# Recurrent heads: TensorE makes the scores of two levels one behind the other, then two halves of a projection tile, instead of taking turns

**Profile.** How to read it: one execution, slowest core, us unless ns; L and a number is a source line. 1 busy time by engine, 2 the same in 40 slices (tenths; PEclk the granted TensorE clock), 3 DMA queues, 4 the chain that set the end, 5 groups by cost and what they waited for, 6 DMA issues and landing times. The chain is left out here.

```text
span 3065.6 us, 46238 instructions
## 1 busy us (share of the span) xinstructions
PE 3019.7 (99%) x17676; PEld 2405.9 (78%) x17676; DVE 1562.7 (51%) x2642; ACT 1065.5 (35%) x2222; POOL 1669.5 (54%) x950
## 2 busy tenths in 40 slices
PE   9999999999999999999999999999999999999998
PEld 7888897777776877777778888788777887878886
DVE  4671301344446045454551156354777898777732
ACT  2120202443434144444441122464888223121110
POOL 7676665555545544444348787570000787756664
PEclk9999999999999999999999999999999999999999
DMA  4222322555553432323235545233333222322321
GB/s 166 97 97 99 137 90 97 179 203 194 177 191 143 150 103 73 101 82 101 97 112 218 203 172 172 90 105 111 129 134 129 100 94 78 104 85 98 99 97 55
DMA packets 110860, 380.24 MB, mean 124 GB/s; under 512 B 12976, under 2 KB 15280, under 8 KB 110512
## 3 DMA queue, kind: packets, MB, share of 16 engines
q1 hardware_dynamic: 102576, 364.07, 34.8%
q10 hardware_dynamic: 8064, 13.21, 1.3%
HBM read 331.09 MB, written 43.52 MB: 122 GB/s over the span
## 5 line engine op out<-in xcount | busy, mean ns | idle before, releaser
L333 PE MATMUL psum<-arena_r,ring_r 128*128 128x512 f32 (+1 forms) x3344 | 1292.3, 386 | 0.0
L331 PE MATMUL psum<-arena_r,arena_r 128*128 128x512 f32 (+1 forms) x3064 | 1205.9, 394 | 13.2 <-POOLq L324 2.8
L332 PE MATMUL psum<-arena_r,arena_r 128*128 128x512 f32 (+1 forms) x3064 | 1181.6, 386 | 0.0
L321 POOL TENSOR_SCALAR arena_r<-ring 128x1024 fp32r<-128x1024 f32 x424 | 456.6, 1077 | 1176.2 <-PE psum L333 686.6
L323 POOL TENSOR_TENSOR ring_r<-ring,arena_r 128x1024 fp32r<-128x1024 f32 x426 | 1049.0, 2462 | 65.7 <-issue 40.2
L333 PEld LDWEIGHTS psum<-arena_r,ring_r 128*128 128x128 f32 x3344 | 629.2, 188 | 128.6
L331 PEld LDWEIGHTS psum<-arena_r,arena_r 128*128 128x128 f32 x3064 | 576.4, 188 | 152.2 <-issue 26.1
L332 PEld LDWEIGHTS psum<-arena_r,arena_r 128*128 128x128 f32 x3064 | 576.6, 188 | 115.5 <-issue 4.8
L1080 DVE SCALAR_TENSOR_TENSOR arena<-arena,con,psum 128x256 f32<-128x256 f32 x64 | 30.7, 480 | 365.4 <-PE psum L1002 365.4
L279 POOL TENSOR_TENSOR ring_r<-ring,arena_r 128x1024 fp32r<-128x1024 f32 x36 | 88.4, 2455 | 101.7 <-ACT arena_r L273 99.4
L1657 DVE SCALAR_TENSOR_TENSOR arena<-arena,con,psum 128x128 f32<-128x128 f32 (+1 forms) x64 | 35.0, 547 | 212.2 <-PE psum L1507 212.2
(11 more groups left out here) (435 smaller groups left out, 4007.2 us busy)
## 6 DMA issues: line engine op xcount, KB each, us to landing
ring<-in_weights SPq DMA_DIRECT2D x535, 512.0 KB, 3.3
ring_r<-half_store SPq DMA_DIRECT2D x72, 512.0 KB, 4.2
half_store<-arena_r SPq DMA_DIRECT2D x36, 512.0 KB, 5.0
half_store<-ring_r SPq DMA_DIRECT2D x36, 512.0 KB, 5.8
gate_store<-arena ACTq DMA_DIRECT2D x14, 256.0 KB, 3.9
arena<-in_x_t SPq DMA_DIRECT2D x8, 256.0 KB, 4.9
arena<-arena ACTq DMA_DIRECT2D x16, 128.0 KB, 3.4
arena<-gate_store ACTq DMA_DIRECT2D x1, 2048.0 KB, 12.8
```

Of the source, the lines that this page charges most:

```text
L321: nc.gpsimd.tensor_scalar(hi_part(t), src, 1.0, 1.0, ALU.mult, ALU.mult)
L331: nc.tensor.matmul(out, w_hi, a_hi, start=start, stop=False)
L332: nc.tensor.matmul(out, w_hi, a_lo, start=False, stop=False)
L333: return nc.tensor.matmul(out, w_lo, a_hi, start=False, stop=stop)
```

**Old kernel.**

- median of 3 runs: 3066.25 us
- the profiled execution, its own time: 3067.18 us
- its span: 3065.6 us
- TensorE busy: 3019.7 us (99%)
- VectorE busy: 1562.7 us (51%)
- ScalarE busy: 1065.5 us (35%)
- GpSimd busy: 1669.5 us (54%)
- clock granted to TensorE, mean: 0.997 of full speed
- recurrent heads: 2126.7 to 2384.0 us of the span

**Task.**

```
def step(state, inp):
    qc, kc, vc, fc = inp
    b = cumsum(fc, axis=2)
    o_inter = einsum('bhtd,bhde->bhte', qc * exp(b), state)
    rel = b[:, :, :, None, :] - b[:, :, None, :, :]
    decay = where(tril, exp(minimum(rel, 0.0)), 0.0)
    scores = einsum('bhtd,bhsd,bhtsd->bhts', qc, kc, decay)
    o = o_inter + einsum('bhts,bhse->bhte', scores, vc)
    ...
```

**Change tried.** In TensorE's loop the scores of two levels are issued together, in the even slots, and none in the odd ones. The order per head was: scores 0, half, (outputs), scores 1, half, scores 2, half, scores 3, half, and so on. It becomes: scores 0, scores 1, half, (outputs), half, scores 2, scores 3, half, half, scores 4, scores 5, key turn, half, (mean square), key turn, half, scores 6, scores 7, chunk sums, half, chunk sums, half. Waits, banks, buffers and the orders of all other engines stay as they are.

```diff
                 for hd in range(KT):
                     for i in range(NS):
-                        scores(NS * hd + i)
+                        if i % 2 == 0:
+                            scores(NS * hd + i)
+                            scores(NS * hd + i + 1)
                         if hd and i == (5 if hd + 1 < KT else 2):
                             mean_square(pe, hd - 1)
                         if i in (4, 5):
```

**Effect.** Run time went up by 1.2%.

The changed kernel takes 3104.2 us (median of 4 runs; 3101.51 to 3105.78) where the kernel before took 3065.0 beside it: 1.2% slower, ratio 1.0121 with a 95% interval of 1.0109 to 1.0133. The forecast was 3101.0, range 3087 to 3109. The profiled execution took 3105.78.

What follows compares the result with a forecast made beforehand. TensorE was taken to bound the kernel, with a ScalarE-VectorE chain close behind. Loop and last head +26.2, clock drops +8.5, together +34.7 on a 3067.18 us execution: 3101.9, median 3101.0, range 3087 to 3109.

Steps and rivals of the forecast that it cites:

- The loop: Recurrent heads: level 1's scores, outputs, square, ScalarE and VectorE, next head's level 1; 35.98 us a head, was 32.38.
- That the square heads the path: ScalarE's square, released by the outputs at X + 6.12, starts the 29.82 us path to the next head's level 1.
- the tightest is the gates: Of path steps reading TensorE's work, ScalarE's gates (X + 15.6) come closest to waiting, yet find it done in time.
- The other pairs: Level 3 waits 0.7 us, level 5 none, level 7's bank about 0.4, all without adding to the loop.
- The last head: Waits for levels 5 and 7 make head 7 take 31.8 us from outputs to outputs instead of 30.59.
- The sum without the clock: Recurrent heads lengthen by +26.2 us: +24.96 up to head 6's outputs, the rest in the last head.
- (A): Rival: TensorE waits in the heads but its clock holds; +26.2 us, 3092.5; chance 0.28 with up to two drops.
- (B): Rival: TensorE keeps bounding the heads and each gains 4 x 0.20 us from fewer switches; 3060.2; chance 0.05.
- (C): Rival: the wait is not paid once per head, the square not heading the path; +8 to +12 us, 3076; chance 0.08.
- (D): Rival: waits of pairs just replace TensorE's switches, time within 6 us of no change; chance 0.04.
- The clock: TensorE's waits of about 3.3 us drop its clock to 1.2 GHz: five drops of 1.7 us, 8.5; bounds 0 to 12.
- The saved switches: In the heads, 32 score-group entries and exits of 0.20 us vanish, at most 6.4, worth nothing as outside the loop.

Runs made afterwards that it cites:

- the later tries: Three outputs-first kernels with level 2's differences made early: all pairs, levels 2 and 3 single, or level 3's multiply moved ahead; 3068.1, 3068.3 and 3068.6 us.
- the last two tries: Outputs first, level 2's differences early, last head mostly single: levels 2 and 3 single (3068.3 us), or pairs kept with level 3's multiply earlier (3068.6 us).

**Why the prediction was right.**

**The loop.** Right to the hundredth. X to X was forecast as 35.98 and is 35.97 in the one head at full clock, and 35.95 to 36.10 in all heads with the wait filled. Its terms, outputs at X + 3.24 and 29.82 from the square to level 1, measured 3.25 and 29.79. So close a fit is luck in part: the forecast gave the path an error of 0.3 us. That the first pair alone costs everything (3103.2) and the other three next to nothing (3068.3) shows that the loop needs just that one moved score; readying level 1 sooner (3073.9) shows that it runs through VectorE's multiply.

**That the square heads the path.** True in the changed kernel, where it waits for the outputs in all 7 heads, and not the whole truth. The step on the reads of TensorE's work, "the tightest is the gates", was wrong. The pick of level 2 was tighter than the gates: the path through it is only 1.3 us shorter than the one through the square (15.80 against 17.12 from X to the gates). It stays hidden while the square waits, and takes over as soon as that is gone (3096.8). The sum did not suffer, since the longer of two parallel paths counts; my expectation of 3062 to 3068 did.

**Head 0's wait** was put at 1.4 and is 1.35, head 1's at 2.4 and is 2.19; the later ones, forecast at 3.3, are 3.10 to 3.24. **The other pairs:** level 3 waits 0.63 to 0.66 (forecast 0.7), level 7's bank 0.44 to 0.50 (0.4), both inside the loop's slack, as the run without the first pair confirms. **The last head:** level 5's wait 1.50, level 7's 1.62, outputs to outputs 31.87 (2390.30 to 2422.17) where 31.8 was forecast.

**The sum without the clock,** +26.2, measured +26.24 in the stage with the wait filled.

**The rivals.** (A) fails by the clock alone, and the filled wait (3093.3) is where it would have been, 3092.5. (B), (C) and (D) fail by the wait of about 3 us in every head from 2 on and by the time itself.

**The clock.** The kind was right and the size close: five drops of 1.7, 8.5 us, were forecast; there are six of 1.6, in heads 2 to 7 (4.84 less 3.25 for each), 9.6 us, and 26.2 + 9.6 = 35.8 is the 35.85 by which the stage grew. The bounds had been 0 to 12. The count of five was a choice between the bounds, made by the nearer of two examples, and that it came so near is luck: those examples could not settle it. At the place of the first of them, with 2.22 us of idle time before 946.67, the kernel before with level 2's differences early (the control) kept its clock:

```profile
947.60:951.00 3.40, 3.40 (x17) 2.81 (x16) 3.16 (x5) 0.00 (x0) 0.00 (x0) 1.00 0.00 0
```

The Trainium skill, "TensorE: Matmul & The Clock Gate", "Why this matters for your kernels", had pointed to the upper end, and the trace agrees with six of the seven waits.

**The total.** The forecast of 3101.0 is 3.2 us under the measured median. The clock's term was 1.1 short; the rest lies outside the stage, where the starts alone scatter by 8.3.

**The saved switches.** Forecast to lie outside the loop and to be worth nothing: so it is there. But they are worth nothing outside the loop too (3068.3 without the first pair, 3068.1 to 3068.6 in the later tries), which rival B, the faster case, had not reckoned with. It priced them at 0.80 a head.

What binds in their place can be read from the traces, one of each kernel. In the kernel before, ScalarE shows no wait for TensorE from square to square in the middle heads: the square's 0.17 is put down to issue, and the exponential of level 2 waits for VectorE. This round of ScalarE and VectorE takes the same 32.38 us as TensorE's own work, and from this I argue that shortening TensorE alone gives nothing; the control shows that shortening the other alone gives nothing either (its square waits 2.74 for the outputs, heads of 32.5). In the outputs-first kernel the square's 0.17 is again put down to issue, and TensorE waits 0.87 for level 3 in every head. Without the first pair the square's 0.20 is put down to the outputs, so there the two are all but level, and TensorE waits 0.46 for the far copy. With the outputs first and level 2's differences early that round is loosened, and the square waits 2.73 for the outputs, but the heads stay at 32.25: the bound is then a path from the outputs through the square, one exponential and one multiply to level 3's scores (0.86), and TensorE's work from there. In the last two tries the square waits 2.73 too; ScalarE is then idle for under 1 us in all down to its far copy of level 5, which releases level 7's bank (0.82 and 0.91), and TensorE's work leads on to the next outputs.

The Trainium skill, "TensorEngine Tiling (Array Packing)", "Tiling Modes", has each change of mode drain TensorE; the rows agree in that a switch costs something (0.20), and no run here turned it into time. The second group in a pair costs 0.30 (0.76 for two against 0.46), less than the 0.39 assumed and below its lower bound of 0.35; it changed nothing.

**What stays open.** The heads with the outputs first never came under 32.2 us, although the four pairs save 4 x 0.29, about 1.2 us, in each. The paths named above are read from one trace of each kernel and not tested by runs of their own, and whether some order gains is not known. Nor was the 2.7 us ahead of the stage followed up, beyond its being within the scatter of the runs.

**What to carry to other kernels.**

On the engine that leads, working through its queue in order, an instruction issued earlier drags its wait ahead of everything queued behind it. Follow that queue through the other engines until it comes back to what is waited for: if it does, the length of the loop is the new beat, and what it was meant to save no longer counts. When taking such a path away, compute the next longest one first, and price waits of about 3 us on TensorE with what the clock takes on top.

**What the runs showed of the hardware.**

- TensorE's granted clock fell to the 1.2 GHz level at each of the waits of 2.90 us and more in the first-pair-alone run and behind those of 3.10 to 3.24 in the changed kernel, not behind one of 2.19 there; yet it fell at one of 2.20 in the run with the square moved, and behind the 2.23 of the earlier trace rows, where the control kernel, at the same place and with 2.22, kept it. Around 2.2 us it goes either way. Nor is the length of the last idle time all that counts: in the kernel before the clock is 0.50 from 905.8 to 909.1, where the last idle time of note was 1.89 us, and from 731.7 to 735.0, where it was 0.87. The lower level held for some 3.4 us, and in the stage it cost 1.6.
- With the square moved, the clock stayed low for twice as long, some 6.7 us, in three heads (2232.7 to 2239.4, 2270.2 to 2276.9, 2379.4 to 2386.2, each at 0.50). Why was not tested.
- Matmuls that nobody reads, laid into a wait, made the kernel 11 us faster (3104.2 to 3093.3, and the stage 9.6) by keeping the clock.
- A second group of scores (128x32 weights) directly behind a first takes 0.30, against the 0.39 between other matmuls plus 0.20 for entry and exit.
